# Hybrid block on eight cores: the weight stream read in transfers of three, three and four tiles instead of two

### Which function is being tuned?

```python
xn = rmsnorm(x, norm_g[l])
memn = rmsnorm(mem, mem_norm_g[l])
(s_u, s_z, c_h, c_b, c_c, c_z, a_q, a_k, a_v, a_z, m_q, m_z) = jnp.split(xn @ w_in[l], split_at, axis=-1)
y_ssm = ssm_branch(s_u, ...) * jax.nn.silu(s_z)
y_conv = conv_branch(c_h, c_b, c_c, conv_w[l]) * jax.nn.silu(c_z)
y_att = swa_branch(a_q, a_k, a_v, ...) * jax.nn.silu(a_z)
y_mem = mem_branch(m_q, memn, w_mem_kv[l], ...) * jax.nn.silu(m_z)
merged = jnp.zeros_like(x)
for bi, yb in enumerate((y_ssm, y_conv, y_att, y_mem)):
    gate = jax.nn.sigmoid(xn @ w_merge[l, bi] + b_merge[l, bi])
    merged = merged + gate * (yb @ w_branch[l, bi])
x = x + merged @ w_out[l]
```

### What was edited?

The tiles of each ten are read in runs of three, three and four, wherever the run begins at tile 3 or later and ends by tile 203. Tiles 3 to 202 then come in 40 transfers of three tiles (24 KB on a partition) and 20 of four (32 KB); tiles 0, 1, 2 and 203 come alone. The host's layout follows, with the gap of 128 floats after each row of a transfer. A transfer waits until the last of its tiles' slots is free. The order of the products, the ring and the other transfers are as before.

```diff
+FIRST_RUN = 3
...
+RUNS = ((0, 3), (3, 3), (6, 4))
+
+def run_of(t, shared):
+    for slot, size in RUNS:
+        first = t - t % RAW + slot
+        if FIRST_RUN <= first <= t < first + size <= shared:
+            return first, size
+    return t, 1
+
+def offset_of(t, shared):
+    return sum(P * (run_of(n, shared)[1] * UNITS * UC + GAP) for n in range(t) if run_of(n, shared)[0] == n)
...
-    stream = dram("in_stream", (shared // 2, P, 2 * UNITS * UC + GAP))
+    stream = dram("in_stream", (offset_of(shared, shared),))
...
-        def paired(t):
-
-            return 2 <= t < shared
-
         def issued(t0, t1):
 
-            return [t for t in range(t0, t1) if not (paired(t) and t % 2)]
+            return [t for t in range(t0, t1) if run_of(t, shared)[0] == t]
 
         def landing(t):
 
-            first = t - t % 2 if paired(t) else t
+            first = run_of(t, shared)[0]
             return s_raw[first % RAW], 16 * len([n for n in issued(0, first + 1) if n % RAW == first % RAW])
...
             def load(t):
-                last = t + 1 if paired(t) else t
+                size = run_of(t, shared)[1]
+                last = t + size - 1
                 if last >= RAW:
                     sp.wait_ge(s_mm, UNITS * (last - RAW + 1))
                 landed = s_raw[t % RAW]
-                n0 = t % 2 * UNITS * UC
-                if paired(t):
-                    dst = raw[:, t % RAW:t % RAW + 2, :].rearrange("p t n -> p (t n)")
-                    sp.dma_start(dst, stream[t // 2, :, 0:2 * UNITS * UC]).then_inc(landed, 16)
-                elif t < shared:
-                    sp.dma_start(raw[:, t % RAW, :], stream[t // 2, :, n0:n0 + UNITS * UC]).then_inc(landed, 16)
+                if t < shared:
+                    dst = raw[:, t % RAW:t % RAW + size, :].rearrange("p t n -> p (t n)")
+                    src = bass.AP(tensor=stream.tensor, offset=offset_of(t, shared),
+                                  ap=[[size * UNITS * UC + GAP, P], [1, size * UNITS * UC]])
+                    sp.dma_start(dst, src).then_inc(landed, 16)
```

More of the change, by code:

```diff
@@ L1569 @@
     stream = tiles([unit(g, i) for g, i in units[:shared]])
-    stream = stream.reshape(-1, 2, P, UNITS * UC).transpose(0, 2, 1, 3).reshape(-1, P, 2 * UNITS * UC)
-    stream = np.concatenate([stream, np.zeros((*stream.shape[:2], GAP), np.float32)], 2)
+    gap = np.zeros((P, GAP), np.float32)
+    stream = np.concatenate([np.concatenate([*stream[t:t + run_of(t, len(stream))[1]], gap], 1).reshape(-1)
+                             for t in range(len(stream)) if run_of(t, len(stream))[0] == t])
     w_out = [tiles([a["w_out"][0][i * P:(i + 1) * P, h * W:(h + 1) * W] for g, i in units[shared:]])
```

### What does the profiler show before the change?

How to read it: one execution, slowest core, us unless ns; L and a number is a source line. 1 busy time by engine, 2 the same in 40 slices (tenths; PEclk the granted TensorE clock), 3 DMA queues, 4 the chain that set the end, 5 groups by cost and what they waited for, 6 DMA issues and landing times.

```text
span 684.8 us, 6924 instructions; the slowest of 8 cores (681.7 to 684.8 us)
## 1 busy us (share of the span) xinstructions
PE 607.5 (89%) x3030; PEld 238.0 (35%) x3030; DVE 127.1 (19%) x194; ACT 78.4 (11%) x139; POOL 147.8 (22%) x200
## 2 busy tenths in 40 slices
PE   1799979999999999999989999999977699965786
PEld 0233323333333344433433554434422333321233
DVE  3010003050073000000000000022079381200010
ACT  1022002000201152000002222202100000100000
POOL 4203030000295010060000111039657451000000
PEclk9899998898899899999999999999999899999999
DMA  8999999999999999999999999999999999999995
GB/s 258 337 341 340 332 342 342 344 337 342 342 336 340 343 341 343 342 334 341 342 348 334 339 342 344 337 342 346 346 342 345 343 337 331 344 347 343 345 346 180
DMA packets 17870, 229.30 MB, mean 335 GB/s; under 512 B 2432, under 2 KB 2720, under 8 KB 3376
## 3 DMA queue, kind: packets, MB, share of 16 engines
q1 hardware_dynamic: 16848, 226.95, 97.2%
q10 hardware_dynamic: 992, 1.91, 0.9%
HBM read 228.58 MB, written 0.27 MB: 334 GB/s over the span
## 4 chain that ended last, share of the span: by engine, by line
PE 68%; DMA 25%; DVE 3%; POOL 2%; issue 1%; SPq 1%; ACT 0%; POOLq 0%; DVEq 0%
PE acc L606 32%; DMA raw<-in_stream 21%; PE acc L640 17%; PE acc L619 4%; DMA raw<-in_w_out 4%; PE acc L623 2%; DVE own_w L1318 2%; PE side L749 2%; PE side L712 2%; PE acc L613 1%; PE side L740 1%; PE acc L836 1%; POOL own_z L1536 0%; POOL own_t L1537 0%; PE acc L598 0%
## 5 line engine op out<-in xcount | busy, mean ns | idle before, releaser
L606 PE MATMUL acc<-raw,xs_prm 128*64 128x512 f32 x960 | 236.2, 630 | 20.2 <-DMA raw<-in_stream 13.2
L606 PEld LDWEIGHTS acc<-raw,xs_prm 128*64 128x64 f32 x960 | 65.1, 142 | 157.8 <-issue 133.2
L640 PE MATMUL acc<-raw,m_cols 128*128 128x512 f32 x128 | 62.9, 637 | 2.0 <-DMA raw<-in_stream 2.0
L640 PE MATMUL acc<-raw,x_own 128*128 128x512 f32 x96 | 49.5, 612 | 0.0
L640 PEld LDWEIGHTS acc<-raw,m_cols 128*128 128x128 f32 x128 | 24.3, 201 | 39.0 <-issue 38.0
L640 PE MATMUL acc<-raw,x_lo 128*128 128x512 f32 x64 | 36.3, 651 | 0.0
L1436 POOL TENSOR_TENSOR tab<-decay,cosines 128x512 f32<-128x512 f32 x4 | 5.1, 1267 | 135.0 <-PE side L740 91.9
L619 PE MATMUL acc<-raw,xs_prm 128*64 128x512 f32 x128 | 31.9, 608 | 0.0
L430 POOL TENSOR_SCALAR stat<-stat 128x2 f32<-128x2 f32 (+2 forms) x5 | 1.0, 196 | 134.9 <-DVE stat L1232 82.8
L1318 DVE TENSOR_TENSOR_SCAN own_w<-ssm_par,own_z 128x64 f32<-128x64 f32 x64 | 26.7, 498 | 2.6 <-POOL own_z L1517 2.6
L640 PEld LDWEIGHTS acc<-raw,x_own 128*128 128x128 f32 x96 | 18.3, 197 | 23.1 <-issue 22.9
(11 more groups left out here) (286 smaller groups left out, 527.2 us busy)
## 6 DMA issues: line engine op xcount, KB each, us to landing
raw<-in_stream SPq DMA_DIRECT2D x101, 2048.0 KB, 23.1
raw<-in_w_out SPq DMA_DIRECT2D x7, 1024.0 KB, 25.5
raw<-in_stream SPq DMA_DIRECT2D x2, 1024.0 KB, 10.7
mem_rows<-in_mem SPq DMA_DIRECT2D x1, 2048.0 KB, 18.2
x_rest<-in_x_rest_t SPq DMA_DIRECT2D x1, 1536.0 KB, 29.0
bc<-in_ssm_bc ACTq DMA_DIRECT2D x1, 1024.0 KB, 14.2
raw<-in_w_out SPq DMA_DIRECT2D x2, 512.0 KB, 24.7
xs_prm<-in_x_own_t SPq DMA_DIRECT2D x1, 697.0 KB, 5.6
```

Source lines behind the costliest of these rows:

```text
L606: last = pe.matmul(acc[half[h], g.banks[0], :], y[:, i, :], w[h], start=first, stop=final and not g.gate)
L640: last = pe.matmul(acc[:, b, :], a, w[k], start=kt == 0, stop=kt == g.kts - 1)
```

### How long did it take before?

| | before |
|---|---|
| median of 3 runs | 687.38 us |
| the profiled execution | 686.66 us, span 684.8 us |
| spans of the 8 cores | 681.7 to 684.8 us |
| mean granted TensorE clock, by core | 0.939 to 0.961 |
| moved by DMA on the slowest core | 229.30 MB in 17870 packets, mean 335 GB/s |
| TensorE matmul busy | 607.5 us (89%) |
| DVE, ACT, POOL busy | 127.1, 78.4, 147.8 us |
| chain that ended last | PE 68%, DMA 25%, DVE 3%, POOL 2% |

### What was expected?

The prediction took the kernel to be bound by its transfers where the change acts. With 0 for a dry queue and 1.2 us gained from fewer packets, 687.4 - 1.2 = 686.2 us, range 681.5 to 690.5.

### Did it help?

New time over old: 1.0202, so slower.

The kernel with runs of three, three and four tiles takes 700.34 us (median of 6 runs, 696.65 to 704.97) against 687.10 us before (median of 6 runs, 686.02 to 687.92). The ratio is 1.0202, 95% interval 1.0157 to 1.0248: slower, clear of the noise, and outside the predicted range. The interval lies on both sides of 1.02, so whether the loss is over 2% is not settled.

A forecast was written before the change was run, and what follows sets the result against it.

The forecast's parts named there:

- Transfers set the end: From 20 us to 640 us the kernel is bound by its transfers, DMA share 0.99 to 1.01 at 333 to 347 GB/s.
- The queue cannot run dry: Transfer queue: at least 11 us of older transfers stand ahead; later release takes at most 6.2 us; term 0.
- Fewer packets gain 1.2 us, at most 2.9: Weight transfers: 480 rows per engine instead of 800, at most 9 ns a packet, 2.9 us; 1.2 us taken.
- The strongest way to the other side: Rows 24.5 and 32.5 KB apart read less evenly by eight cores: rate 0.7% lower over 620 us, end 691.5 us.

### Why was the prediction wrong?

**The main cause.** The change makes the queue of the 16 transfer engines run dry. It was measured as 9.5 us more idle time of the engines on average over the cores (10.1 to 19.6 us) at nearly the same busy time (673.0 and 672.1 us). The average span grew by 8.6 us, and the slowest core came to lie 5.1 us above the average instead of 1.8. Together that is the 11.9 us between the two profiled executions; the medians of the runs differ by 13.2 us (687.10 to 700.34 us, ratio 1.0202, interval 1.0157 to 1.0248). It takes both sides of the ring at once: TensorE may begin on three or four tiles only when all have landed, and the next three or four are asked for only when all are used. With both of these rules kept but every packet held to 16 KB, the kernel took 1.0101 times as long as before (interval 1.0039 to 1.0163). With both taken away in the same memory layout it took 0.9956 times (0.9885 to 1.0026).

**Transfers set the end: right.** At full share they move the same 340 GB/s or so before and after. The busy time of the engines hardly changed, so the longer span is idle time of theirs, and it shows in the middle of the stream: from 380 to 480 us they were busy for a share of 0.93 to 0.96 on the eight cores, where it had been 0.99 to 1.00.

**The queue cannot run dry: wrong, and this is the step that failed.** The prediction had at least 11 us of older transfers ahead of each new one and took at most two tiles, 6.2 us, off that for the later release. It held that the later landing costs nothing while transfers set the end. The 11 us hold for the slowest core (the smallest is 11.1 us), though core 7 in the same profile comes down to 7.0 us. What was too small is the 6.2 us. A later landing also starts TensorE later and so delays the release once more; at the prediction's own size of a step, an estimate, once 6.2 us leaves some of the 11, and twice leaves nothing.

The runs bear that out. With small packets the engines idled 10.6 us where only TensorE waited for the whole three or four tiles, and 10.2 us where only the next issue waited until all were used. They idled 10.2 us with neither rule and 15.8 us with both (means of four cores). On the slowest core of each profile, the transfer that begins with tile 16 was issued at 62.1 us after the change and at 46.3 us before, 15.8 us later. Of these, 7.5 us are the wait for tile 9 instead of tile 7, and 5.6 us the later start of TensorE on tile 6 (44.7 instead of 39.2 us). The last 2.8 us are a part that the prediction did not have: after a wait of 3.3 us for the data TensorE's granted clock read 0.50, and the first eight products of tile 6 took 6.43 instead of 3.67 us. Before the change 17.7 us of older transfers stood ahead of that transfer; now it was issued just 0.5 us before the previous one landed, and from 60 to 64 us the engines were busy for a share of 0.39. On core 6, where the same products ran at the full clock, the issue came 2.8 us sooner and the share was 0.96. Later the clock has no part in it: between 380 and 480 us it read 1.00, and a transfer of four tiles was issued at 414.9 us, 2.0 us before the previous one landed, with a share of 0.57 around it.

The Trainium skill, "DMA: Bandwidth & Descriptors", section "Anatomy of one DMA — SWDGE (gpsimd) path", says that the transfer engines wait on no semaphores: any such wait happens on the issuing sequencer, ahead of the dispatch. The trace agrees. SyncE's queue is what waits for TensorE, up to 22.3 us at a time, and behind such a wait the engines find their queues empty.

**Fewer packets gain 1.2 us, at most 2.9: not seen.** The busy time fell by 0.9 us on average over the cores in one pair of profiles, with 5616 fewer packets in the weight queue. In a second set of profiles, packets of up to 32 KB kept the engines busy 673.3 us and packets of up to 16 KB 670.8 us, the other way. The prediction's 9 ns a packet came from another queue, with packets of 1.9 KB, as 99 less 90 ns. The 99 rests on a share printed as 0.9%, so the difference can be anything from about 4 to 15 ns, and no run here shows it for packets of 16 KB and more.

**The strongest way to the other side named the wrong mechanism.** It was to be rows spaced wider in memory, read at a lower rate. With that spacing and small parts the loss was gone (0.9956, interval 0.9885 to 1.0026).

**What stays open.** How much of the loss is due to the large packets themselves. With the same rules and small packets one run took 694.1 us, against 696.4 to 698.0 us for the change beside it, which would be 0.3 to 0.5% of the time. The ratios 1.0101 (small packets) and 1.0202 or 1.0167 (the change, in two sets of runs) would leave 0.7 to 1.0%. How much of the loss is due to TensorE's lower clock after a wait was not separated either. With half of the sum left out in three of the kernel's products (km, u and akv) the change still took 1.0109 times as long as the kernel before (interval 1.0077 to 1.0141), at a lower TensorE clock. So the share of the loss that belongs to the first half of the kernel is not settled. A deeper ring with the large transfers was not tried.

### What carries over to other kernels?

In a ring of fixed size, count the size of a transfer twice: once for the wait until it has landed, and once for the wait until it is used up. What is left of the ring must cover the longest moment in which the consumer is slow; here 10 tiles in pairs left 11 us on the slowest core, and 10 tiles in threes and fours left 0.5 us at the worst places. A consumer that has to wait may come back slower, as TensorE did here at a granted clock of 0.50. The warning sign in a profile is the margin between the issue of a transfer and the landing of the one ahead of it: it was 11.1 us or more on the slowest core before, and 2.0 and 0.5 us at holes after, while the mean DMA share still read 97%.

### What was not expected of the hardware?

- The coarse ring sets the cores apart. In the same launch, with the same bytes and program, core 6 idled 13.7 us and ended at 684.6 us, while core 3 idled 26.5 us and ended at 696.5 us; before, all lay within 3.1 us. Why the cores part is not shown; core 6 is the one that ran the first products of tile 6 at the full clock (3.67 us), where the other seven took 5.2 to 6.4 us.
- A transfer engine's work per byte hardly depends on the packet between 16 and 32 KB: 673.0 us busy with pairs, 672.1 us with runs of three and four, from one pair of profiles.
- Less work for TensorE lowered its granted clock: with half of three products left out, the mean fell from 0.946 to 0.887 on the slowest core, and to 0.87 between 120 and 320 us, where it had been 1.00. In those 200 us TensorE was busy 177.3 instead of 194.2 us.
